# A gated feed-forward layer with two-level products of seven: VectorE's other work is dealt out between the additions from PSUM, one pass is moved back, and the convolution runs over 1024 tokens at once

## What was changed

The step of each item now has three places on VectorE: before c22 of the item before, before c11, and between c11 and c12. `steps_of` deals the combinations, the convolution, the multiplications and the operand sums out to these places. The convolution of a pair was two calls of four long instructions on 512 tokens each (and a few on one or two columns); it is now four instructions on nearly 1024 tokens, all in the step of item 6, in three places. The gate's outputs lie in one buffer of 1024 tokens, two of them in turn. Pass 4 of an item stands behind pass 3 of the next instead of before its pass 6, and ScalarE's copies, first taps and silus are ordered anew. After the last item, pair 10 does its combination C12, first taps and the whole convolution before the sums of the following product's second step.

```diff
@@ placement of the outputs of the seven products (tiles)
-    a_, c_, f_ = [two_rows(30), two_rows(32)], [two_rows(31), two_rows(33)], [two_rows(47), two_of(O0 + 6, 1)]
+    a_, c_, f_ = [two_of(30, 0), two_of(32, 0)], [two_of(30, 1), two_of(32, 1)], [two_rows(47), two_of(O0 + 6, 1)]
+    both_halves = lambda t: env.words(t, 0, 2 * T).rearrange("p (r t) -> p r t", r=2)
+    gate_rows, hid_rows = [both_halves(30), both_halves(32)], both_halves(46)
...
-            key = {1: ("conv", q - 1, 0), 2: ("C21", q - 1), 6: ("conv", q - 1, 1), 7: ("mul", q - 1, 0), 5: ("mul", q - 1, 1), 4: ("C11", q),
+            key = {1: ("conv", q - 2, 3), 2: ("C21", q - 1), 6: ("conv", q - 2, 3), 7: ("mul", q - 1, 0), 5: ("mul", q - 1, 1), 4: ("C11", q),
...
+        conv_steps = lambda g: ([("conv", g, 0)], [("conv", g, 1), ("conv", g, 2)], [("conv", g, 3)])
+
+        def steps_of(n):
+
+            if n < 9:
+                return [], {5: [("U2", 0)], 6: [("C11", 0), ("U3", 0)], 7: [("U4", 0)], 8: [("C22", 0), ("C21", 0)]}.get(n, []), []
+            q, p = (1, (1, 2, 3, 4, 6)[n - 9]) if n < 14 else ((n - 14) // 7 + 2, (n - 14) % 7)
+            g = q - 1
+            if p == 0:
+                return [("C21", g)], [], []
+            if p == 1:
+                return [("C12", g)], [], []
+            if p == 2:
+                return conv_steps(g)
+            if p == 3:
+                return [("U2", 1)] if q == 1 else [], [("mul", g, 0)], [("mul", g, 1)]
+            if q == 1:
+                return {4: ([("C11", 1), ("T3", 0)], [("T1", 0), ("U3", 1)], [("T2", 0)]), 6: ([("T4", 0)], [("U4", 1)], [("C22", 1)])}[p]
+            return {4: ([("U2", q), ("T3", g)], [("C11", q)], [("T1", g)]), 5: ([("U3", q)], [("T2", g)], [("T4", g)]),
+                    6: ([("U4", q)], [("C22", q)], [])}[p]
+
+        def silus_after(n):
+
+            g = 0 if n == 10 else (n - 16) // 7 + 1 if n >= 16 and (n - 16) % 7 == 0 else None
+            return g if n < LAST_N else None
...
+            return 0 if n == 9 else (n - 15) // 7 + 1 if 15 <= n < LAST_N and (n - 15) % 7 == 0 else None
...
@@ ScalarE
-            def first_tap(g, h):
-                hidden.wait(act, ("C11", "C12")[h], g)
-                if h == 0:
+            def first_tap(g, r):
+                hidden.wait(act, "C12", g)
+                if r == 0:
                     if g:
                         act.wait_ge(*stored(g - 1))
                     else:
                         made_late.wait(act, at_item[0, 3], "p1")
-                        hidden.wait(act, "C12", 0)
-                for r in range(2):
-                    ins = nc.scalar.activation(hid(h)[:, r, :], (a_, c_)[h][g > 0][:, r, :], ACT.Identity, scale=tap(2, 2 * g + r))
-                copy.mark(ins, "tap", g, h)
+                copy.mark(nc.scalar.activation(hid_rows[:, r, :], gate_rows[g % 2][:, r, :], ACT.Identity, scale=tap(2, 2 * g + r)), "tap", g, r)
...
-                elif n < LAST_N:
+                if two_level(n):
                     quads.copy(act, n, "t1")
+                if silus_after(n - 1) is not None:
+                    silu(silus_after(n - 1), 1)
+                if two_level(n):
                     quads.copy(act, n, "t5")
-                for key in tapped(n)[0]:
-                    first_tap(*key)
-                if activated(n) is not None:
-                    silu(activated(n), 0)
+                    quads.copy(act, n, "t2")
+                if tapped(n) is not None:
+                    first_tap(tapped(n), 0)
                 if two_level(n - 1):
                     quads.copy(act, n - 1, "c21")
-                if two_level(n):
-                    quads.copy(act, n, "t2")
-                if activated(n) is not None:
-                    silu(activated(n), 1)
-                for key in tapped(n)[1]:
-                    first_tap(*key)
+                if tapped(n) is not None:
+                    first_tap(tapped(n), 1)
+                if silus_after(n) is not None:
+                    silu(silus_after(n), 0)
+            first_tap(10, 0)
             first_tap(10, 1)
             silu(10, 0)
...
@@ VectorE
-            def conv(g, h):
-                copy.wait(dve, "tap", g, h)
-                to, from_ = hid(h), (a_, c_)[h][g > 0]
-                taps = lambda j: [tap(j, 2 * g + r) for r in range(2)]
-                if h == 0:
-                    v_.tensor_copy(past, from_[:, :, HALF - 2:HALF])
-                base = step.n
-                for r in range(2):
-                    step.mark(v_.scalar_tensor_tensor(to[:, r, 1:], from_[:, r, 0:HALF - 1], taps(1)[r], to[:, r, 1:], ALU.mult, ALU.add))
-                for r in range(2):
-                    dve.wait_ge(tap_done, base + 1 + r)
-                    ins = v_.scalar_tensor_tensor(to[:, r, 2:], from_[:, r, 0:HALF - 2], taps(0)[r], to[:, r, 2:], ALU.mult, ALU.add)
-                if h:
-                    for r in range(2):
-                        step.mark(v_.scalar_tensor_tensor(to[:, r, 0:2], past[:, r, :], taps(0)[r], to[:, r, 0:2], ALU.mult, ALU.add))
-                    for r in range(2):
-                        dve.wait_ge(tap_done, base + 3 + r)
-                        ins = v_.scalar_tensor_tensor(to[:, r, 0:1], past[:, r, 1:2], taps(1)[r], to[:, r, 0:1], ALU.mult, ALU.add)
-                hidden.mark(ins, "conv", g, h)
+            def conv(g, k):
+                r, back = k % 2, 1 + k // 2
+                if k > 1:
+                    hidden.wait(dve, "conv", g, k - 2)
+                else:
+                    copy.wait(dve, "tap", g, r)
+                to, from_ = hid_rows[:, r, back:], gate_rows[g % 2][:, r, 0:T - back]
+                hidden.mark(v_.scalar_tensor_tensor(to, from_, tap(2 - back, 2 * g + r), to, ALU.mult, ALU.add), "conv", g, k)
...
             for n in range(LAST_N + 1):
+                first, second, third = steps_of(n)
+                for key in first:
+                    add_up(key)
                 if two_level(n - 1):
                     quads.add_block(dve, n - 1, "c22")
                 if n == 3:
...
-                for key in added_after(n - 2)[1:]:
+                for key in second:
                     add_up(key)
                 if two_level(n):
                     quads.add_block(dve, n, "c11")
-                    if n == LAST_N - 1:
-                        late.right_sums(dve, 0)
+                for key in third:
+                    add_up(key)
+                if n == LAST_N - 1:
+                    late.right_sums(dve, 0)
+                if two_level(n):
                     quads.add_block(dve, n, "c12")
-                for key in added_after(n - 1)[:1]:
-                    add_up(key)
...
-            conv(10, 1)
+            combine("C12", 10)
+            for k in range(4):
+                conv(10, k)
             late.right_sums(dve, 1)
-            for key in ends(10)[2:]:
-                add_up(key)
+            mul(10, 0)
+            mul(10, 1)
+            for o in ("T3", "T1", "T2", "T4"):
+                sum_of_hidden(o, 10)
...
@@ order of the passes
 PASSES = ((1, 0), (7, -1), (5, 0), (2, 0), (4, -1), (6, 0), (3, 0))
+LATE_PASSES = ((1, 0), (7, -1), (5, 0), (2, 0), (6, 0), (3, 0), (4, -1))
...
-            for n, m in passes(LAST_N, quads.plain):
+            for n, m in passes(LAST_N, quads.plain, LATE_PASSES):
```

More of the change, by code:

```diff
@@ L1752, in rest_of_first_block @@
     two_rows = lambda t: env.tile(t).rearrange("p (r t) -> p r t", r=2)
-    a_, c_, f_ = [two_rows(30), two_rows(32)], [two_rows(31), two_rows(33)], [two_rows(47), two_of(O0 + 6, 1)]
+    a_, c_, f_ = [two_of(30, 0), two_of(32, 0)], [two_of(30, 1), two_of(32, 1)], [two_rows(47), two_of(O0 + 6, 1)]
+    both_halves = lambda t: env.words(t, 0, 2 * T).rearrange("p (r t) -> p r t", r=2)
+    gate_rows, hid_rows = [both_halves(30), both_halves(32)], both_halves(46)
     d_, e_ = [two_of(O0, 1), two_rows(6)], [two_of(O0 + 2, 1), two_rows(7)]
     b_ = [two_of(O0 + 4, 1), two_of(O0 + 6, 1)]
-    out_of = lambda q, m1: {1: a_[q > 0], 2: b_[q == 1], 6: c_[q > 0], 7: d_[q > 0], 5: e_[q > 0], 4: b_[0], 3: f_[q > 0]}[m1]
+    out_of = lambda q, m1: {1: a_[q % 2], 2: b_[q == 1], 6: c_[q % 2], 7: d_[q > 0], 5: e_[q > 0], 4: b_[0], 3: f_[q > 0]}[m1]
     t_new = {"T3": half_of(env, O0, 0, 1), "T2": half_of(env, O0, 1, 1), "T4": half_of(env, O0, 2, 1)}
     hid = lambda h: two_of(46, h)
-    past = env.small_words[:, HALF:HALF + 4].rearrange("p (r t) -> p r t", r=2)
     flat = env.cfh.rearrange("p i t -> p (i t)")
@@ L1929, in before_late_load @@
             elif n >= 12:
-                hidden.wait(sp, "conv", 10, 1)
+                hidden.wait(sp, "conv", 10, 3)
             elif what < 2:
@@ L1971, in blocks_in_order @@
             for n in range(LAST_N + 1):
-                order += [("c22", n - 1)] * two_level(n - 1)
+                first, second, third = steps_of(n)
+                order += first + [("c22", n - 1)] * two_level(n - 1)
                 if n == 3:
```

(42 more changed lines are left out.)

## What the kernel has to compute

```python
D_FF = 2816; FFN_CONV = 3
hn = rms_norm(h, norm_ffn_g)
gate = causal_depthwise_conv(hn @ w_ffn_gate, ffn_conv_w)      # 3 taps over the tokens
h = h + (silu(gate) * (hn @ w_ffn_up)) @ w_ffn_down
```

## Baseline

| | before |
|---|---|
| median of 3 runs | 3280.38 us (3279.18 to 3282.25) |
| the profiled execution | 3280.2 us, span 3278.4 us |
| TensorE matmul busy, whole kernel | 3098.1 us (95%) |
| VectorE busy | 2024.9 us (62%) |
| GpSimd busy | 1293.7 us (39%) |
| ScalarE busy | 864.7 us (26%) |
| the first layer's passes (L3634, `Quads.product`) | from about 875 to about 1400 us of the span |

### Its profile

One profiled execution on the slowest core, in us unless ns is written; L12 is line 12 of the kernel. 1 busy time (PEld: TensorE's weight loads), 2 busy tenths in 40 slices (PEclk: granted clock), 3 DMA queues, 4 the chain that ended last, 5 costly groups with the idle time before them and its releaser, 6 DMA issues.

```text
span 3278.4 us, 35350 instructions
## 1 busy us (share of the span) xinstructions
PE 3098.1 (95%) x13146; PEld 2088.2 (64%) x13146; DVE 2024.9 (62%) x2806; ACT 864.7 (26%) x1552; POOL 1293.7 (39%) x1025
## 2 busy tenths in 40 slices
PE   8997998999888898899999999999999999999997
PEld 3455564864577776788844454544554588888886
DVE  2386887733777777777733846664113755577877
ACT  3343334321222322200022333413212344410002
POOL 0010110003676766645621000053013698865555
PEclk9998999999999999999999999999999999999998
DMA  4220111242222222275512211112112233367552
GB/s 138 66 64 27 52 37 45 91 142 77 77 97 71 74 71 74 94 254 215 180 51 75 69 52 52 52 52 79 63 52 90 97 129 139 119 225 256 213 192 96
DMA packets 206281, 335.74 MB, mean 102 GB/s; under 512 B 10144, under 2 KB 123296, under 8 KB 205344
## 3 DMA queue, kind: packets, MB, share of 16 engines
q1 hardware_dynamic: 206112, 333.47, 29.4%
HBM read 269.21 MB, written 64.23 MB: 102 GB/s over the span
## 4 chain that ended last, share of the span: by engine, by line
PE 78%; DVE 13%; issue 3%; POOL 2%; ACT 2%; DMA 1%; SPq 0%; DVEq 0%; POOLq 0%; ACTq 0%
PE psum L3634 17%; PE psum L3905 15%; PE psum L181 10%; PE psum L2690 8%; PE psum L407 7%; PE psum L2083 3%; PE psum L4472 3%; PE psum L3651 3%; DVE arena L2350 1%; PE psum L563 1%; DVE arena L1380 1%; DVE arena L1378 1%; DVE arena L2389 1%; DVE arena L2353 1%; DVE arena L3679 1%
## 5 line engine op out<-in xcount | busy, mean ns | idle before, releaser
L3634 PE MATMUL psum<-arena 128*128 128x256 f32 x2632 | 621.0, 390 | 81.7 <-DVE arena L3679 76.8
L3634 PEld LDWEIGHTS psum<-arena 128*128 128x128 f32 x2632 | 510.7, 195 | 171.4 <-DVE arena L3679 85.9
L3905 PE MATMUL psum<-arena 128*128 128x256 f32 x2660 | 582.4, 382 | 11.5 <-POOL arena L3931 6.4
L3905 PEld LDWEIGHTS psum<-arena 128*128 128x128 f32 x2660 | 508.2, 191 | 84.3 <-POOL arena L3931 7.6
L407 PE MATMUL psum<-arena 128*128 128x512 f32 x768 | 338.2, 599 | 7.2 <-DVE arena L1236 4.9
L181 PE MATMUL psum<-arena 128*128 128x512 f32 x768 | 332.4, 592 | 1.5 <-ACT arena L4642 1.5
L407 PEld LDWEIGHTS psum<-arena 128*128 128x128 f32 x768 | 146.3, 192 | 189.8 <-issue 185.0
L181 PEld LDWEIGHTS psum<-arena 128*128 128x128 f32 x768 | 145.8, 190 | 182.1 <-issue 180.6
L2690 PE MATMUL psum<-arena 128*128 128x512 f32 x576 | 250.9, 594 | 0.0
L2690 PEld LDWEIGHTS psum<-arena 128*128 128x128 f32 x576 | 108.8, 190 | 136.0 <-issue 136.0
L3634 PE MATMUL psum<-arena,consts_sb 128*128 128x256 f32 x632 | 157.9, 384 | 3.8 <-POOL consts_sb L3717 3.3
(11 more groups left out here) (543 smaller groups left out, 4854.9 us busy)
## 6 DMA issues: line engine op xcount, KB each, us to landing
arena<-w_in SPq DMA_DIRECT2D x42, 1024.0 KB, 5.3
arena<-mlp_w SPq DMA_DIRECT2D x72, 512.0 KB, 6.9
arena<-w_ffn_down SPq DMA_DIRECT2D x36, 512.0 KB, 7.0
arena<-mlp_w SPq DMA_DIRECT2D x8, 2048.0 KB, 9.1
mlp_hidden_T<-arena SPq DMA_DIRECT2D x32, 512.0 KB, 2.6
arena<-mlp_hidden_T SPq DMA_DIRECT2D x16, 1024.0 KB, 5.6
arena<-w_out SPq DMA_DIRECT2D x12, 1024.0 KB, 5.3
mlp_hidden_B<-arena SPq DMA_DIRECT2D x24, 512.0 KB, 2.6
```

The lines of the kernel that those rows point to most:

```text
L3634: mm = self.env.nc.tensor.matmul(self.ps(n, m), left[:, k, :], right[:, k, :], start=(m in (1, 5, 2) and k == 0), stop=(k == 1), skip_grou ...
L3905: mm = self.env.nc.tensor.matmul(ps[:, 256 * r:256 * r + 256], left[:, s, r * P:(r + 1) * P], right[:, s, :], start=(first and s == 0 and ...
```

## Timing with the edit

The edit saved 2.4% of the run time.

The changed kernel takes 3202.22 us (3200.16 to 3204.39, four runs) against 3281.16 us before: a ratio of 0.976, 95% interval 0.9743 to 0.9777, so 79 us less. The span of the profiled execution fell from 3278.4 to 3202.6 us.

What follows compares the result with a forecast made beforehand. TensorE was taken as the limit, held up once a pair; pairs falling 6.5 us to about 46.5 us give 58 us over nine, the second pair a few more, the tail takes some 3 back: 3221 us, range 3196 to 3252.

Steps and rivals of the forecast that it cites:

- The steady pairs: A pair falls from 53.0 us to about 46.5 us, 6.5 us less; nine pairs give 58 us.
- the second pair: The second pair's items were to give a few us more, on top of the 58 us of nine pairs.
- TensorE was held up in every pair: TensorE stands idle 7.4 us of a 53.0 us pair, nearly all ending on VectorE's addition from PSUM; not all goes.
- The prediction's step: On VectorE, additions get one or two long instructions ahead of them; pass 4 gives c22 two more passes of slack.
- The size of the convolution: On VectorE, eight long convolution instructions, 11.2 us a pair, become four, estimated at 2.2 us each.
- VectorE as a whole: VectorE, busy 39.26 of 50 us before, is left about 38 us a pair, still below TensorE.
- The rival in which the new instructions take 2.9 us: Convolution instructions run at 2.9 us beside GpSimd, silus hold up copies over 8 us a pair: 3295 us; slower 0.04.
- this path: In item 6's step, ScalarE's copies t1 and t5 stand behind silus awaiting the convolution's end: 2 to 3 us a pair.
- The slower matmuls behind a wait: On TensorE, the wait is followed by slower matmuls; the 196 matmuls of a pair need at most 43.4 us.
- The tail: Pair 10's convolution now all comes after the last item; this longer tail takes some 3 us back.
- GpSimd was held to stay well below TensorE: GpSimd, at 36.31 of 50 us, 38.5 us a pair, stays below TensorE.

## Review

### Why the prediction was right in its range and wrong about the cause

**The time.** 3221 us was forecast, with 3196 to 3252 us as the range; 3202.2 us was measured. The gain was 79 us instead of some 60. That the time fell into the range is in part luck: the sum only needs the long wait of TensorE to go, by whatever cause, and its errors ran both ways. The steady pairs gave 25 us more than forecast; the second pair, from which a few us more were expected, gave none (the part ahead of the nine pairs lost 1.9 us), and the end cost 8 us instead of 3.

**That TensorE was held up in every pair, and that the wait would mostly go:** right. TensorE stood idle 7.4 us of a pair, nearly all of it until VectorE's addition from PSUM (56.0 us in 440 us); 6.7 of these went. It was three waits a pair, of about 5.1, 1.7 and 0.2 us.

**The main cause is the shorter convolution on VectorE, not the rearrangement.** The prediction's step was that the additions get only one or two long instructions ahead of them, and that the addition c22, which frees the PSUM bank for pass 4, gets two more passes of slack. With VectorE's other work put back into one place between the additions and pass 4 back at its old position, the kernel took 3207.0 us: both rearrangements together are worth some 5 us here, within the intervals. With the convolution of that kernel then cut back from four instructions of nearly 1024 columns into the old twelve, at the same place and with the same arithmetic, it took 3259.3 us: 52 of the 79 us. In the changed kernel itself the same cutting cost 58.5 us (3260.8 us). What is left, some 20 us, belongs to the rest of the change: the place of the convolution beside light items, ScalarE's order and the buffers; no run separates these three.

**Why so short a saving counts.** Without a wait of TensorE, one c22 may start 7.2 us after the last, about an item (a seventh of a pair, 6.1 us) and two of its passes (1.7 us) less the addition itself. With the convolution between them in four instructions, 6.84 us, they stood 7.8 us apart and TensorE waited 0.57 us; in twelve, 10.75 us, they stood 11.7 us apart and TensorE waited 4.49 us. Every microsecond beyond the slack is paid in full, once a pair.

**The size of the convolution was priced by its long instructions only.** The prediction counted 11.2 us a pair before and 8.8 us after. Left out were the four pieces of one or two columns, 0.72 to 0.76 us each before, 2.9 us a pair. They cost 37 us of the total when put back, more than twice what halving the long ones cost (15 us). An instruction of the new kind took 2.0 us in the mean (64.7 us for 32), near the 2.2 us estimated. So the convolution fell from 14.1 to 8.1 us a pair, by 6.0 us and not by 2.4. VectorE as a whole was put at about 38 us a pair (39.26 of 50 us less 2.4 us a pair would be 39.2) and was busy 32.9. The rival in which the new instructions take 2.9 us and the time becomes 3295 us did not come about.

**The late pass helps only where nothing else waits for the same work.** The pass order alone, in the kernel before, gave 26 us (3253.6 us). The wait for c22 went, but a silu on ScalarE then stood 6.71 us until the end of the same convolution, with the copies from PSUM behind it, and TensorE waited 5.15 us for a copy. The prediction named this path, and expected 2 to 3 us a pair through it in the changed kernel; in fact all idle time of TensorE came to 0.8 us a pair. A pair was forecast at 46.5 us and took 43.7; 2.8 us in nine pairs are 25 us, more than the 19 us by which the gain was forecast too small.

**The slower matmuls behind a wait were counted, a little too low.** The prediction allowed at most 43.4 us for a pair's matmuls; measured were 42.9 us busy, and 45.6 us before. So with the waits gone a pair won 2.7 us in matmul speed besides the 6.7 us of idle time; 2.2 us were allowed for. Behind one wait of 5.08 us 20 matmul records took 7.40 us, where 20 of 56 records in 12.25 us make 4.4. The granted clock in the windows of the steady pairs was 0.93 to 0.98 before and 1.00 after. On the Trainium skill's page "TensorE: Matmul & The Clock Gate", Part 1, the array has two levels, 1.2 and 2.4 GHz, and falls to the lower one when idle. The trace agrees: in the steady pairs before, the first records behind the 5 us waits run at about half speed, four in 1.8 to 2.1 us, and those behind waits of 1.7 us and less at full speed, four in 1.13 us.

**The tail was priced too low.** Some 3 us were expected from the convolution of the last pair, which now all follows the last item. Behind the stage 3.8 us were lost; no run shows how much of it is that convolution. The larger part came where none was expected: a wait of 7.80 us (1.49 us before) on the last item's final addition. Ahead of it, VectorE waits 5.75 us for a load of hidden values for the next product, and then makes four sums for it. This timeline of the changed kernel shows it:

```profile
1304.29 1.20 DVE L3959 TENSOR_TENSOR arena<-arena 128x512 f32<-128x512 f32 x1 [5.75 <-DMA arena<-ffn_hidden_B]
1305.42 0.68 DVE L3960 TENSOR_TENSOR arena<-arena 128x512 f32<-128x512 f32 x1
1306.02 0.68 DVE L3962 TENSOR_TENSOR arena<-arena 128x512 f32<-128x512 f32 x1
1306.73 0.69 DVE L3964 TENSOR_TENSOR arena<-arena 128x512 f32<-128x512 f32 x1
1307.34 0.42 DVE L3667 TENSOR_TENSOR arena<-psum,consts_sb 128x256 f32<-128x256 f32 x1
1307.68 1.22 DVE L2368 TENSOR_TENSOR arena<-arena 128x1024 f32<-128x1024 f32 x1
1308.81 0.42 DVE L3667 TENSOR_TENSOR arena<-psum,conformer 128x256 f32<-128x256 f32 x1
```

The order is that of before; TensorE now gets there before the load has landed. The wait is also there in the kernel with both rearrangements undone (8.71 us).

**GpSimd was held to stay well below TensorE; it did not.** It was put at 38.5 us a pair and was busy 42.8 (48.99 of 50 us in a pair of 43.70). It now sits as close to the limit as TensorE, whose few remaining waits in the steady pairs mostly end on its sums. With GpSimd so full, a further gain from the rearrangements could not have shown; in the kernels with twelve pieces, where GpSimd was busy only 38.5 to 40.3 of 50 us, they gave nothing either (3260.8 us with them, 3259.3 us without).

### What to carry to other kernels

Count the short instructions of an engine that runs in program order, and price them from the trace: an instruction of one column cost 0.68 to 0.76 us here, and four of one or two columns in each pair were worth 37 us. Compare each stretch of side work with the slack of what stands behind it in the queue; beyond the slack, the lateness is paid in full, and behind waits of 5 us once more in matmul speed. When a rearrangement and a shortening come in one change, undo the shortening alone first: here the late pass gave 26 us of 79 while the convolution was long, and nothing once it was short.

### What the runs showed of the hardware

Cutting one VectorE operation into more pieces costs far more while GpSimd is at work. A piece of one column took 0.68 us in the mean, and the shortest of one or two columns 0.21 us, while GpSimd's 256-column sums took 0.72 us at their shortest. On the Trainium skill's page "SBUF — State Buffer", section "Who interferes with whom", a VectorE instruction with two SBUF inputs and a GpSimd instruction that reads SBUF exclude each other, and the later one waits until the first is done. The trace fits this: in the 10.75 us of twelve pieces ten GpSimd sums of 256 columns started, in the 6.84 us of four pieces five, as if the two engines took turns by instruction.

The last pair's convolution runs with GpSimd idle, and shows the same cutting without it. Both lines are from kernels with VectorE's other work in one place and pass 4 early: the first with four instructions (GpSimd idle for 22.56 us, until 1329.56), the second with twelve (idle for 24.46 us, until 1378.62):

```profile
1320.07 4.87 DVE L2343 SCALAR_TENSOR_TENSOR arena<-arena,cols_sb 128x1023 f32<-128x1023 f32 x4 [1.22 <-ACT arena L2248]
```

```profile
1369.22 5.90 DVE L2344 SCALAR_TENSOR_TENSOR arena<-arena,cols_sb 128x511 f32<-128x511 f32 x12 [1.22 <-ACT arena L2248]
```

Eight more instructions cost 1.0 us there, and 3.9 us beside a busy GpSimd. The kernel before says the same. This is its VectorE at the end of the stage, where GpSimd is idle from 1385.4 to 1401.44 us:

```profile
1396.33 1.40 DVE L2353 SCALAR_TENSOR_TENSOR arena<-arena,cols_sb 128x510 f32<-128x510 f32 x2
1397.65 0.34 DVE L2356 SCALAR_TENSOR_TENSOR arena<-small_sb,cols_sb,arena 128x2 f32<-128x2 f32 x2
1397.91 0.34 DVE L2359 SCALAR_TENSOR_TENSOR arena<-small_sb,cols_sb,arena 128x1 f32<-128x1 f32 x2
```

Two pieces of one or two columns take 0.34 us there, and 1.35 to 1.44 us from 1195 to 1198 us, in the steady pairs. Two pieces of 510 columns take 1.40 us there, and 2.35 and 3.98 us in the steady pair around 1190 us; the two of 511 columns at 1180.68 us, which also fall where GpSimd is idle (1179.27 to 1181.95 us), take 1.40 us as well. No run silenced GpSimd through the whole of the steady part.

The other side of it: GpSimd's 1024-column sums, 2.35 us before, took 3.15 and 3.34 us in two of four places in the changed kernel, and its busy time rose by 61.5 us with as many instructions.
